# An encoder block on eight cores: new order of the first group's work and loads, and a root on ScalarE for the last 1/rms

## What was changed

The columns of `w_in` are laid out as four GLU chunks, v and u, and loaded in parts: GLU chunks 0 and 1, v in two halves, GLU chunks 2 and 3, u. The first load waits for x's second tile, and x's tiles 4 to 7 are asked for when the fourth GLU chunk has landed instead of when the first load of GLU weights has. TensorE computes GLU chunks 0 and 1 ahead of v, the first in two halves of 256 columns, and chunks 2 and 3 after v, with the halo between. VectorE builds the convolution's weights `cw` ahead of the first GLU, and scales tiles 5 to 7 at other places. The load of `w_s`, the matmul and copy of the bias row `bsb`, the halo's GLU and the row sums of `w_s` move to other places of their engines' programs; v's first tiles use PSUM banks 6, 7, 0, 1. The last tile's 1/rms is a root on ScalarE and a reciprocal on VectorE, which also scales both halves; ScalarE takes one root early.

```diff
 # sync_program
             sp.wait_ge(s["d_wb0"], 16)
+            sp.dma_start(out=wstf[:], in_=wst_d...)
+            store_h(0, 0)
+            store_h(0, 1)
+            sp.wait_ge(s["d_wb3"], 16)
             sp.wait_ge(s["a_sq1"], 4)
             for k in range(4):
                 load_x(4 + k)
-            store_h(0, 0)
-            store_h(0, 1)
+            store_h(0, 2)
             sp.wait_ge(s["v_gluh"], 1)
             sp.dma_start(out=h_d[:, 0:HALO]..., in_=hsth...)
-            store_h(0, 2)
             transpose_tile(tile_of(4))
 # pool_program
-            gp.wait_ge(s["d_x0"], 16)
-            load_win(0, 0, 2048, "d_wv0")
             x_rsqrt(0)
-            load_win(0, 2048, 4096, "d_wv1")
+            gp.wait_ge(s["d_x1"], 16)
+            load_win(0, 2048, "d_wb0")
             x_rsqrt(1)
-            load_win(1, 0, 4096, "d_wb0")
+            load_win(2048, 4096, "d_wb1")
             x_rsqrt(2)
-            load_win(2, 0, 4096, "d_wb1")
+            load_win(8192, 10240, "d_wv0")
             x_rsqrt(3)
-            load_win(3, 0, 4096, "d_wu")
+            load_win(10240, 12288, "d_wv1")
             x_rsqrt(4)
+            load_win(4096, 6144, "d_wb2")
+            load_win(6144, 8192, "d_wb3")
+            load_win(12288, 16384, "d_wu")
 ...
-            y_rsqrt_last()
 # tensor_program
+            def z_b_first():
+                pe.wait_ge(s["d_wb0"], 16)
+                bg, ba = ZB_BANKS[0]
+                wait_bank(bg, ba)
+                for hf in range(2):
+                    pe.wait_ge(s["a_T"], 2 * hf + 2)
+                    for b, c0 in ((bg, 128), (ba, 0)):
+                        for dc in range(8):
+                            ins = pe.matmul(bank(b)[:, 256 * hf:256 * hf + 256], lhsT=win_b[:, 0, dc, c0:c0 + 128],
+                                            rhs=xsT[0][:, dc, 256 * hf:256 * hf + 256], start=(dc == 0), stop=(dc == 7))
 ...
             transposes(0, 0)
             transposes(1, 1)
-            z_v_half(0, 0)
+            pe.wait_ge(s["d_bs"], 16)
+            pe.matmul(bank(6), lhsT=ones[0:1, :], rhs=bsrow[0:1, :], ...)
             transposes(2, 0)
-            z_v_half(1, 0)
             transposes(3, 1)
-            z_v_half(2, 0)
-            z_v_half(0, 1)
-            z_v_half(1, 1)
+            z_b_first()
             transposes(HALO_N, 0, HALO)
-            z_v_half(3, 0)
-            z_v_half(2, 1)
-            z_v_half(3, 1)
+            z_b(0, 1)
+            for hf in range(2):
+                for j in range(4):
+                    z_v_half(j, hf)
+            z_b(0, 2)
+            z_halo()
+            pe.matmul(bank(7), lhsT=ones, rhs=tmp, ...)
+            z_b(0, 3)
 # scalar_program
             x_square(0)
-            act.copy(out=bsb, ...)
             x_square(1)
 ...
+            tanh(glu_of(0, 0), ...)
             evacuate(HALO_N, 0, HALO)
+            tanh(glu_of(0, 1), ...)
             (gelu_v of tiles 0 to 3)
-            (tanh 0, tanh 1, tanh of the halo, tanh 2, x_square 4 and 5, tanh 3, x_square 6 and 7, gelu_u 0 ...)
+            (tanh 2, tanh of the halo, x_square 4, tanh 3, x_square 5 and 6, gelu_u 0, x_square 7, gelu_u 1 ...)
 ...
             for j in range(4):
+                if j == 2:
+                    act.activation(out=std, in_=ss3[:, 0:1], func=AF.Sqrt, scale=1.0).then_inc(s["a_std"], 1)
                 y_square(NT - 4 + j)
-            act.wait_ge(s["g_r3"], NT)
-            act.activation(out=ot[3][:, 512:1024], in_=ot[3][:, 512:1024], func=AF.Identity, scale=r3[:, NT - 1:NT])
+            act.activation(out=std, in_=ss3h, func=AF.Sqrt, scale=1.0, bias=ss3e).then_inc(s["a_std"], 1)
+            act.wait_ge(s["v_out"], NT + 1)
             act.dma_start(out=y_v[:, NT - 1, 512:1024], in_=ot[3][:, 512:1024]).then_inc(s["d_yh"], 16)
 # vector_program
             xs_tile(0)
-            xs_tile(1)
             dve.tensor_copy(out=grow[:], in_=bank(4, 1024))
+            xs_tile(1)
 ...
+            dve.scalar_tensor_tensor(out=cw[:], ...)
+            glu(glu_of(0, 0), ...)                         # were among v_stats and v_normal
+            glu(glu_of(0, 1), ...)
 ...
             xs_tile(4)
             glu(glu_of(0, 3), ...)
-            xs_tile(5)
             for h in range(4):
                 gate_u(i, h)
-                if i == 0 and h < 2:
-                    xs_tile(6 + h)
+                if i == 0 and h == 0:
+                    xs_tile(5)
+                elif i == 0 and h == 1:
+                    xs_tile(6)
+                    xs_tile(7)
 ...
             def output_last():
-                (two products of the last tile with g3row; output(NT - 2); one half times r3)
+                dve.tensor_scalar(out=ss3e, in0=ss3[:, t:t + 1], scalar1=RMS_EPS, scalar2=1.0, op0=ALU.add, op1=ALU.mult)
+                output(NT - 2)
+                dve.wait_ge(s["a_std"], 2)
+                dve.reciprocal(out=r3[:, t:t + 1], in_=std)
+                for lo in (0, 512):
+                    dve.scalar_tensor_tensor(out=ot[3][:, lo:lo + 512], in0=xres[:, t, lo:lo + 512], scalar=r3[:, t:t + 1],
+                                             in1=g3row[:, lo:lo + 512], op0=ALU.mult, op1=ALU.mult).then_inc(s["v_out"], 1)
```

More of the change, by code:

```diff
@@ L40 @@
 SEMS = (
-    "d_cpk", "d_g1", "d_xh", "d_x0", "d_x1", "d_x2", "d_x3", "d_wb0", "d_wb1", "d_wv0", "d_wv1", "d_wu", "d_wst", "d_bs", "d_wout",
+    "d_cpk", "d_g1", "d_xh", "d_x0", "d_x1", "d_x2", "d_x3", "d_wb0", "d_wb1", "d_wb2", "d_wb3", "d_wv0", "d_wv1", "d_wu", "d_wst", "d_bs", "d_wout",
     "d_g2", "d_g3", "d_wa_0", "d_wa_1", "d_wb_0", "d_wb_1", "d_wm", "d_wd_0", "d_wd_1", "d_hsth", "d_hst0", "d_hst1", "d_hst2", "d_hst3", "d_hs0", "d_hs1",
     "d_T0", "d_T1", "d_y0", "d_y1", "d_y2", "d_y3", "d_yh",
-    "a_warm", "a_bs", "a_sq1", "a_T", "a_gv", "a_gu", "a_th", "a_thh", "a_cT", "a_cn", "a_si", "a_sq2", "a_sl", "a_sq3", "a_lh", "a_oh",
+    "a_warm", "a_bs", "a_sq1", "a_T", "a_gv", "a_gu", "a_th", "a_thh", "a_cT", "a_cn", "a_si", "a_sq2", "a_sl", "a_sq3", "a_lh", "a_std",
     "v_small", "v_grow", "v_cw", "v_wst", "v_ones", "v_bias", "v_xs", "v_glu", "v_gluh", "v_vst", "v_vn", "v_tmp", "v_ya", "v_cst",
-    "v_res", "v_act", "v_acc", "v_lh", "v_og", "v_out",
+    "v_res", "v_act", "v_acc", "v_lh", "v_eps", "v_r3", "v_out",
     "p_T", "p_g", "p_bs", "p_rs", "p_zh", "p_zb", "p_zv", "p_sp", "p_zu", "p_cv", "p_E1", "p_E2", "p_F", "p_gu", "p_dn", "p_lh",
@@ L121, in build_program @@
         win_f = place(o_win, [128, 4 * 4096], BF16)
-        win = win_f.rearrange("p (q c n) -> p q c n", q=4, c=8)
+        win_b = win_f[:, 0:8192].rearrange("p (k c n) -> p k c n", k=4, c=8)
+        win_v = win_f[:, 8192:12288].rearrange("p (c n) -> p c n", c=8)
+        win_u = win_f[:, 12288:16384].rearrange("p (c n) -> p c n", c=8)
         o_wout = region(16384)
@@ L182, in build_program @@
         ss3h = stats[:, 221:222]
+        ss3e = stats[:, 222:223]
+        std = stats[:, 223:224]
         HALO_N = 4
@@ L208, in build_program @@
         ZV_BANKS = [2, 3, 4, 5]
+        ZV0_BANKS = [6, 7, 0, 1]
         E1_BANKS = [6, 7, 0, 1]
@@ L230, in sync_program @@
             sp.dma_start(out=xh[0:HALO, :], in_=xh_d).then_inc(s["d_xh"], 16)
-            sp.dma_start(out=wstf[:], in_=wst_d.rearrange("p (h i) -> p h i", h=4)).then_inc(s["d_wst"], 16)
             def load_x(t):
@@ L272, in sync_program @@
             sp.wait_ge(s["d_wb0"], 16)
+            sp.dma_start(out=wstf[:], in_=wst_d.rearrange("p (h i) -> p h i", h=4)).then_inc(s["d_wst"], 16)
+            store_h(0, 0)
+            store_h(0, 1)
+            sp.wait_ge(s["d_wb3"], 16)
             sp.wait_ge(s["a_sq1"], 4)
@@ L360, in y_rsqrt @@
                 rsqrt(r3[:, t:t + 1], ss3[:, t:t + 1], RMS_EPS, "g_r3")
[L362 to L371, removed]
             def load_gate_up(p):
@@ L391, in load_down, with load_win @@
                 gp.dma_start(out=wdb[b][:, 0:1024 * n], in_=wd_d[:, f0:f0 + 1024 * n]).then_inc(s[f"d_wd_{b}"], 16)
-            def load_win(q, lo, hi, done):
-                lo, hi = 4096 * q + lo, 4096 * q + hi
+            def load_win(lo, hi, done):
                 gp.dma_start(out=win_f[:, lo:hi], in_=win_d[:, lo:hi]).then_inc(s[done], 16)
@@ L465, in z_b @@
                 m = glu_of(g, k)
-                pe.wait_ge(s[f"d_wb{k // 2}"], 16)
+                pe.wait_ge(s[f"d_wb{k}"], 16)
                 bg, ba = ZB_BANKS[k]
-                for b, c0 in ((bg, 256 + 128 * (k % 2)), (ba, 128 * (k % 2))):
+                for b, c0 in ((bg, 128), (ba, 0)):
                     wait_bank(b)
                     for dc in range(8):
-                        ins = pe.matmul(bank(b), lhsT=win[:, 1 + k // 2, dc, c0:c0 + 128], rhs=xsT[g % 2][:, dc, :],
+                        ins = pe.matmul(bank(b), lhsT=win_b[:, k, dc, c0:c0 + 128], rhs=xsT[g % 2][:, dc, :],
                                         start=(dc == 0), stop=(dc == 7))
@@ L474, in z_b @@
                     held[b] = (s["v_glu"], m + 1)
```

(118 more changed lines are left out.)

## What the kernel has to compute

```python
xn = rms_norm(x, norm1_g)
z = xn @ w_in                                  # 1024 -> 2048: u, v, a, g of 512 each
u, v = split(gelu(z[..., :1024]))              # gMLP: spatial gating per block of 128 rows
y_a = u * (mask(w_s) @ layer_norm(v) + b_s)    # per head, mask is chunk-causal
a, g = split(z[..., 1024:])                    # conformer: GLU, causal depthwise conv of 31 taps
y_b = silu(layer_norm(conv(a * sigmoid(g)) + conv_b))
h = x + concat(y_a, y_b) @ w_out
h = h + (silu(n @ w_gate) * (n @ w_up)) @ w_down     # n = rms_norm(h, norm2_g), hidden 2816
y = rms_norm(h, final_norm_g)
```

## Baseline

| what | before |
|---|---|
| time, median of 3 runs | 712.91 us (710.79 to 713.8) |
| the profiled execution: its own time, span of the slowest core | 711.45 us, 709.9 us |
| spans of the eight cores | 702.9 to 709.9 us |
| TensorE busy (matmuls) | 681.6 us, 96% |
| VectorE, ScalarE, GpSimd busy | 308.5, 183.3, 96.2 us |
| 0 to 20 us: TensorE busy, DMA share | 10.74 us, 0.87 |
| 20 to 30 and 30 to 40 us: DMA share | 1.01, 0.99 |
| x's tiles 4 to 7: first issued, first landed | 27.43 us, 13.68 us later |
| TensorE's first `z_v`, `z_b`, `z_u` | 17.02, 27.96, 44.46 us |
| 60 to 80 us: TensorE busy | 17.41 us |

### One profiled run, no edit

The page is one execution under the profiler, slowest core; times in us unless marked ns, Lnnn a source line. Parts: engine busy times, 40 slices in busy tenths (PEclk is TensorE's granted clock), DMA queues, the critical chain, the costliest instruction groups (busy, mean ns, idle before and its releaser), DMA issues.

```text
span 709.9 us, 11019 instructions; the slowest of 8 cores (702.9 to 709.9 us)
## 1 busy us (share of the span) xinstructions
PE 681.6 (96%) x3632; PEld 317.5 (45%) x3696; DVE 308.5 (43%) x371; ACT 183.3 (26%) x301; POOL 96.2 (14%) x216
## 2 busy tenths in 40 slices
PE   4998999999999999999999999999999999999995
PEld 1543544543544544444444444444444444444442
DVE  2477266265464254523323233233333333356535
ACT  4442553553353341111111111111111111123213
POOL 2322233233202310100100000100010000011102
PEclk9999999999999999999999999999999999999998
DMA  8988994397179754391640000730016300022212
GB/s 193 180 209 148 139 230 78 81 164 120 47 126 151 102 82 84 85 160 37 92 87 0 1 1 0 119 60 1 0 18 103 60 0 1 1 90 90 118 60 118
DMA packets 52184, 61.00 MB, mean 86 GB/s; under 512 B 32002, under 2 KB 42370, under 8 KB 51108
## 3 DMA queue, kind: packets, MB, share of 16 engines
q1 hardware_dynamic: 46340, 36.45, 22.7%
q0 software_dynamic: 5648, 23.60, 21.1%
q10 hardware_dynamic: 144, 0.26, 0.1%
HBM read 66.03 MB, written 10.52 MB: 108 GB/s over the span
## 4 chain that ended last, share of the span: by engine, by line
PE 77%; DMA 14%; issue 2%; SPq 2%; DVE 2%; ACT 1%; POOL 1%; POOLq 0%; DVEq 0%; ACTq 0%
PE psall L591 43%; PE psall L604 19%; DMA h_scratch<-arena 4%; PE psall L573 4%; PE psall L529 4%; DMA arena<-arena 4%; PE psall L471 2%; PE psall L619 2%; DMA arena<-w_in 2%; DMA arena<-x 2%; DMA arena<-h_scratch 2%; SPq L253 1%; PE psall L544 1%; PE psall L516 1%; DMA arena<-bsb 1%
## 5 line engine op out<-in xcount | busy, mean ns | idle before, releaser
L591 PE MATMUL psall<-arena 128*128 128x512 bf16 x1379 | 314.3, 379 | 2.6 <-DMA arena<-w_up 0.7
L591 PEld LDWEIGHTS psall<-arena 128*128 128x128 bf16 x1408 | 137.5, 98 | 167.2 <-issue 2.0
L604 PE MATMUL psall<-arena 128*128 128x512 bf16 x627 | 148.5, 379 | 0.7
L983 DVE TENSOR_TENSOR arena<-arena,psall 128x512 bf16<-128x512 f32 x88 | 60.5, 688 | 191.5 <-PE psall L591 183.6
L812 ACT ACTIVATE arena<-psall 128x512 f32<-128x512 f32 x88 | 52.2, 595 | 315.9 <-PE psall L591 315.9
L989 DVE TENSOR_TENSOR arena<-arena,psall 128x1024 f32<-128x1024 f32 x72 | 88.0, 1222 | 84.1 <-PE psall L604 84.1
L604 PEld LDWEIGHTS psall<-arena 128*128 128x128 bf16 x640 | 62.5, 98 | 75.8 <-issue 0.5
L729 ACT ACTIVATE arena<-arena 128x1024 bf16<-128x1024 f32 (+2 forms) x50 | 52.0, 1040 | 104.1 <-DVE arena L975 43.6
L332 POOL TENSOR_SCALAR arena<-arena 128x1 f32<-128x1 f32 (+1 forms) x80 | 23.8, 298 | 274.4 <-ACT arena L729 206.5
L471 PE MATMUL psall<-arena 128*128 128x512 bf16 x248 | 56.1, 379 | 0.4
L573 PE MATMUL psall<-arena 128*128 128x512 bf16 x251 | 55.6, 379 | 0.3
(11 more groups left out here) (72 smaller groups left out, 316.5 us busy)
## 6 DMA issues: line engine op xcount, KB each, us to landing
arena<-h_scratch SPq DMA_DIRECT2D x32, 270.0 KB, 8.3
arena<-x SPq DMA_DIRECT2D x16, 512.0 KB, 10.2
y<-arena SPq DMA_DIRECT2D x15, 512.0 KB, 2.6
arena<-w_gate POOLq DMA_DIRECT2D x9, 512.0 KB, 8.5
arena<-w_up POOLq DMA_DIRECT2D x9, 512.0 KB, 12.6
arena<-w_in POOLq DMA_DIRECT2D x3, 1024.0 KB, 18.5
arena<-w_down POOLq DMA_DIRECT2D x3, 1024.0 KB, 8.8
arena<-w_down POOLq DMA_DIRECT2D x2, 1280.0 KB, 19.6
```

Of the source, the lines that this page charges most:

```text
L591: ins = pe.matmul(bank(bk), lhsT=wt[:, 1024 * c + 128 * dc:1024 * c + 128 * dc + 128], rhs=hnT[g][:, dc, :], start=(dc == 0), stop=(dc == 7))
L604: ins = pe.matmul(bank(bk + hf), lhsT=actT[ui % 2][:, c, 128 * j:128 * j + 128], rhs=wdb[p % 2][:, 1024 * c + 512 * hf:1024 * c + 512 * hf ...
L983: dve.tensor_tensor(out=actT[ui % 2][:, c, :], in0=sl[m % 2], in1=bank(PU_BANKS[m % 2]), op=ALU.mult).then_inc(s["v_act"], 1)
```

## Expected

The prediction took the convolution's wait for h_scratch, set by SyncE's queue, to bound the front. Its +1.0 us there and -0.7 us at the end made about no change: 712.3 us, range 709.0 to 716.0.

## On the chip

Slower: a run takes 0.80% more time than it did.

The changed kernel takes 717.92 us (median of 4 runs, 717.49 to 719.52) beside 712.77 us before: a ratio of 1.0080, 95% interval 1.0053 to 1.0107. It is slower. The profiled execution, 719.52 us with a span of 718.0 us on core 2, is the slowest of the four.

What follows compares the result with a forecast made beforehand.

Steps and rivals of the forecast that it cites:

- the front: First 70 us: worth only what the convolution's second half gains; it starts at 69.94 after 2.39 us idle for h_scratch.
- these loads start 1.0 us later: SyncE's loads of h_scratch, at 54.12 us before, go out 1.0 us later because tiles 5 to 7 are scaled behind gates.
- two chunks ahead of v win nothing on TensorE: TensorE's front: work saved ahead of the wait for h_scratch only lengthens that wait, so no gain.
- Tile 7's wait for tile 5's transpose: VectorE: tile 7 reuses tile 5's buffer, so its scaling starts near 52.5 us instead of 51.34.
- the new order of the scaling: VectorE: tile 5 behind the first gate, tiles 6 and 7 behind the second; h_scratch loads start 1.0 us later.
- x's tiles 4 to 7 arrive when they did: Loads of x: asked for later, but behind the same weights with DMA engines full, so arrival is unchanged.
- the strongest way to 717 us: x's tiles 4 to 7 land 5 us later, moving tile 7 and the h_scratch loads; kernel takes 717 us.
- The end, 0.7 us won: Last tile: GpSimd's two steps go, so the last store goes out near 706.0 us instead of 706.67.
- The two parts: Front and end of the kernel: +1.0 us and -0.7 us, summing to about no change.

## Review

### Why the prediction was wrong

The forecast was 712.3 us, no change; measured were 717.92 us beside 712.77. The main cause of the slowdown is a new stand of TensorE (time in which it waits idle) at the matmul that forms the row sums of w_s. With two GLU chunks ahead of v, v's first GELU starts at 33.2 us on the slowest core, where it started at 25.8 before, and v's chain (GELU, statistics, 1/rms, scaling, two tiles at a time, through ScalarE, VectorE and GpSimd) still takes its length. VectorE masks w_s and does the halo's product behind that chain, the product at 43.95 instead of 38.06 us, and the row sums wait for both; the product, whose PSUM bank they reuse, ends last. TensorE stood 3.65 us there on all eight cores, and then ran the row sums and the fourth GLU chunk partly at a granted clock of 0.50: 2.04 + 5.61 us on the slowest core, where before they took 1.02 + 3.62. With that one matmul put behind the fourth chunk the ratio fell from 1.0080 to 1.0034, and the time from the start of the third GLU chunk to the first matmul of u fell from 15.6 to 10.0 us. With only one GLU chunk ahead of v the stand was 0.98 us.

The 0.34% that remained is not explained by a run. VectorE's bias, which reads the row sums, still came at 45.5 us instead of 41.1, and tile 4's scaling and the fourth GLU stand behind it. That this holds the rest is argued, not shown.

- That the front is worth what the loads of h_scratch move, because the convolution waits for them: borne out. They went out 7.6 us later (medians, 54.48 and 62.08) and the convolution's second half began 7.3 us later.
- That these loads start 1.0 us later, because tiles 5 to 7 are scaled behind the first gates (VectorE's products with u): wrong, and this is the step that failed; it was 7.6 us. I kept the times at which the first gates were ready, as the trace before had them, and moved only the scaling around them. The gates themselves moved, because the work ahead of them, v's chain and the row sums behind it, was reordered: the first matmul of u, which they need, began at 51.76 us instead of 44.45 (medians), and the loads followed it after 10.3 us where they had after 9.9.
- That two chunks ahead of v win nothing on TensorE, since work saved there only lengthens the wait: I treated TensorE's reordering as a shift of a full queue. It also set when the other engines could start, and so made an empty stretch. Filled with matmuls that nothing reads, the stretch stayed as long but the clock stayed at 1.00, and u came 13.5 us behind the start of the third chunk instead of 15.6. So of the 5.6 us that the place of the row sums cost, 2.1 were the clock and 3.4 the stand.
- Tile 7's wait for tile 5's transpose, and the new order of the scaling, priced at 1.0 us: near. The wait is there (0.17 us ahead of tile 7's scaling), and with the old order put back the loads followed the first matmul of u after 8.9 us instead of 10.3. But that kernel took 1.0085 of the time before: it was not what cost the time.
- That x's tiles 4 to 7 arrive when they did: wrong. ScalarE waited for tile 4 and squared it at 44.8 us instead of 40.5 (medians). That they come 5 us later was named as the strongest way to 717 us; the time came out there, but by another mechanism. In the changed kernel VectorE scaled tile 4 straight behind the late bias and then idled 1.7 to 3.2 us for TensorE's fourth chunk. Asked for about 5 us earlier, with the row sums moved, tile 4 was squared only 0.65 us earlier, and the ratio went from 1.0034 to 1.0026, within its intervals.
- The end, 0.7 us won: about right. The last store goes out 0.5 us earlier after the last sum, and the span ends 1.1 us earlier after it.

The two parts do not add up to the kernel's time exactly: in the profiled executions the second half of the convolution is 7.3 us late and the end gives back 1.1, while the medians of the timed runs differ by 5.2 us; the profiled execution of the changed kernel is its slowest one. A wait further on also decides which core is slowest. Near 113 to 123 us TensorE waits, at v of the third group, for tiles that DMA transposes, on some cores of every kernel here, the one before included. With the row-sum matmul moved alone, the four cores that waited 2.0 to 3.5 us there had spans of 709.6 to 710.0 us, and the four that waited 0.3 to 0.4 had 704.0 to 706.1. What decides which cores wait was not tested; a gain of 1 or 2 us in the front may be hidden by it.

That TensorE could not take the fourth chunk, whose inputs were there, while it stood at the row sums follows from the order of its program. The Trainium skill, "PSUM — Partial Sum Buffer", section "Engine vs sequencer instructions", says that matmuls start and complete in program order; the trace agrees (the row sums start at 44.37 us, the fourth chunk at 46.21, right behind them).

### What to carry to other kernels

When a chain through several engines is moved back in TensorE's order, follow it to each instruction of TensorE that comes behind its last step, and compare the ready times there: a slack of 1.6 us became a stand of 3.65. An instruction that waits for another engine belongs behind work whose inputs are there. Where the clock falls behind a stand, it costs more than its length (here 5.6 us for 3.65 us idle); the windows' granted clock shows it.

### What the runs showed of the hardware

- After a stand of 3.65 us the granted clock read 0.50 to 0.68 from 45 to 50 us, and the fourth chunk took 4.3 to 5.7 us instead of 3.62 (on the six cores whose sixteen matmuls are all recorded); with 0.39 us idle in that place it stayed at 1.00.
- Shorter waits did it on some cores and not on others. In the kernel before, the slowest core idled 2.39 us ahead of the convolution's second half, read a granted clock of 0.66 from 70 to 75 us and took 5.32 us for its 64 matmuls; five other cores idled 1.42 to 2.05 us there, stayed at 1.00 and took 3.64. In the changed kernel a wait of 2.40 us at v of the third group was followed by 0.50 on core 2, and one of 2.57 us on core 0 by no fall.
- The first GLU chunk, TensorE's first dense work, took 4.6 to 6.2 us, in 32 matmuls of 256 columns, where the next chunk needed 3.63 for 16 of 512, while the windows from 10 to 30 us read a granted clock of 1.00 on all eight cores.
- With x's tiles 4 to 7 asked for about 5 us earlier, tile 4 was squared 0.65 us earlier in the median. The DMA share of the changed kernel was 0.97 to 1.09 from 30 to 40 us.
- ScalarE's root needs a table load of 1.28 us, which the early root hid in its idle time; the squares after it and the last root needed no further load. The Trainium skill, "ScalarE activation tables: per-element evaluation and per-set limits", section "What a function is on this engine", puts functions of different sets one load of 1283 ns apart; the trace agrees (1.28 us).
